# Column layers with a 512-column moving operand: two matmuls and two eviction halves in place of three matmuls

### What is the reference?

```python
# first block: gate columns of the attention's input, then the Fourier mixer
lqp, lkp = apply_rope(lqp, ang_a), apply_rope(lkp, ang_a)
...
out_lat = gated_out(y_a, y_b, lgate, w_out)
...
def fourier_mixer(h, w_in, w_out):
    b, l, _ = h.shape
    u, gate = jnp.split(h @ w_in, 2, axis=-1)
    ug = u.reshape(b, l, C_GROUPS, C_GROUP_DIM).astype(jnp.float32)
    f = jnp.fft.fft2(ug, axes=(1, 3), norm="ortho").real.astype(h.dtype)
    y = f.reshape(b, l, C_WIDTH) * jax.nn.silu(gate)
    return y @ w_out
# second block: queries over 256 memory rows
    q = (h @ w_q).reshape(bsz, length, MEM_HEADS, MEM_HEAD_DIM)
```

### What does the change do?

The high and the low part of an input now lie in one tensor, so that one moving operand of 512 columns holds both. For each group of 128 output columns there are two matmuls: high weights with 512 columns (into both halves of a bank) and low weights with the 256 high columns (added into one half). A group takes a whole bank, and a block all four. Where the banks are emptied, ScalarE copies one half, and VectorE adds the other half to that copy; for the gates ScalarE then applies SiLU in place. This is done for the gate (4 blocks), the Fourier input (16 blocks) and the memory queries (4 blocks). The side rate of the Fourier gate layer goes from 0.375 to 0.5 steps per k-step.

```diff
+def pe_wide_cols(c, L, x_name, both, x_turn=None, at={}, hi_first=True):
+
+    pe = c.pe
+    begin(pe, L)
+    for n, w in L.blocks:
+        banks = []
+        for j in range(w // P):
+            bank = yield from pe_bank(c, c.lin, (L.name, n, j))
+            banks.append(bank)
+        for k in range(L.K):
...
+            yield from pe.wait_ge(("low", L.name, i), ("low", x_name, k // 4))
+            hi, lo, x = c.w_parts[:, q, 0, 0:w], c.w_parts[:, q, 1, 0:w], both(k)
+            for j in range(w // P):
+                b, a = slice(j * P, (j + 1) * P), 0 if hi_first else 1
+                c.nc.tensor.matmul(pairs(banks[j][:, :]), hi[:, b], x, start=(k == 0), stop=False, skip_group_check=True)
+                mm = c.nc.tensor.matmul(banks[j][:, a * SEQ:(a + 1) * SEQ], lo[:, b], x[:, a, :], start=False,
+                                        stop=(k == L.K - 1), skip_group_check=True)
+                names = [("full", (L.name, n, j))] if k == L.K - 1 else []
...
+def a_first_halves(c, L, dst, ready=lambda b, j: (), func=None):
+
+    def out(b):
+        n, w = L.blocks[b]
+        for j in range(w // P):
+            key = (L.name, n, j)
+            yield from c.a.wait_ge(("full", key), *ready(b, j))
+            c.nc.scalar.copy(dst((n - L.n0) // P + j), c.bank[key][:, 0:SEQ]).then_inc(c.a_out.after(("half", key)), 1)
+        for j in range(w // P if func is not None else 0):
+            x = dst((n - L.n0) // P + j)
+            yield from c.a.wait_ge(("free", (L.name, n, j)))
+            c.nc.scalar.activation(x, x, func).then_inc(c.a_step.after(("done", (L.name, n, j))), 1)
+    return out
+
+
+def v_other_halves(c, L, dst):
+
+    def out(b):
+        n, w = L.blocks[b]
+        for j in range(w // P):
+            key, x = (L.name, n, j), dst((n - L.n0) // P + j)
+            yield from c.v.wait_ge(("half", key))
+            c.nc.vector.tensor_tensor(x, x, c.bank[key][:, SEQ:2 * SEQ], ALU.add).then_inc(c.v_out.after(("free", key)), 1)
+    return out
...
-    yield from pe_split_cols(c, X.gate0, "x", X.cols)
+    yield from pe_wide_cols(c, X.gate0, "x", X.both)
...
-        self.g_lin = Lin("f_g", W, C_WIDTH, 2 * C_WIDTH, kc=4, every=1, rate=0.375)
+        self.g_lin = Lin("f_g", W, C_WIDTH, 2 * C_WIDTH, kc=4, every=1, rate=0.5)
...
-    yield from pe_split_cols(c, X.g_lin, "f_x", X.cols, turn)
-    yield from pe_split_cols(c, X.u_lin, "f_F", X.transformed, at={3: lambda b: channels(b - 1) if b else nothing()})
+    yield from pe_wide_cols(c, X.g_lin, "f_x", X.both, turn)
+    yield from pe_wide_cols(c, X.u_lin, "f_F", X.transformed, hi_first=False,
+                            at={3: lambda b: channels(b - 1) if b else nothing()})
...
-    yield from pe_split_cols(c, X.q_lin, "mem_x", X.cols, turn, at=queries)
+    yield from pe_wide_cols(c, X.q_lin, "mem_x", X.both, turn, at=queries)
```

More of the change, by code:

```diff
@@ L230, in at_r, with pair_r @@
         return t[:, :]
+    def pair_r(self, whole, first, second, n):
+        step = second - first
+        return whole[:, first:first + 2 * step].rearrange("p (a x) -> p a x", a=2)[:, :, 0:n]
     def slot(self, load, *shape):
@@ L504, in pe_split_cols @@
                 yield from pe.aside()
+def pe_wide_cols(c, L, x_name, both, x_turn=None, at={}, hi_first=True):
[7 more added lines that the diff above has]
+        for k in range(L.K):
+            i = L.blocks.index((n, w)) * L.K + k
+            q = c.parts_at["pe"]
+            c.parts_at["pe"] = (q + 1) % BUFS
+            if x_turn is not None and i < L.K and k % 4 == 0:
+                for part in ((0, 1) if k == 0 else (k // 4 + 1,)):
+                    if part < L.K // 4:
+                        yield from x_turn(part)
+            yield from pe.wait_ge(("low", L.name, i), ("low", x_name, k // 4))
[6 more added lines that the diff above has]
+                names = [("full", (L.name, n, j))] if k == L.K - 1 else []
+                names += [("parts_used", (L.name, i))] if j == w // P - 1 else []
+                names += [("used", ("parts", L.name))] if j == w // P - 1 and i == L.last else []
+                if names:
+                    mm.then_inc(c.pe_full.after(*names), 1)
+            if k in at:
+                yield from at[k](i // L.K)
+            if k % L.every == L.every - 1:
+                yield from pe.aside()
@@ L1253, in __init__ @@
         self.xT = [c.at((4 + 8 * w) * K1, KD * SEQ) for w in range(2)]
-        self.parts = [[c.at_r((8 * w + 4 * a) * K1, KD * SEQ) for a in range(2)] for w in range(2)]
+        x_parts = c.at_r(0, 2 * KD * SEQ)
+        self.parts = [[x_parts[:, 0:KD * SEQ], x_parts[:, KD * SEQ:]], [c.at_r((8 + 4 * a) * K1, KD * SEQ) for a in range(2)]]
+        self.x_both = x_parts.rearrange("p (a x) -> p a x", a=2)
         self.gT = c.at(8 * K1, KD, SEQ)
@@ L1289, in rows, with both @@
         return self.parts[t // NT][a][:, k * SEQ + t % NT * P:k * SEQ + (t % NT + 1) * P]
-    def cols(self, a, k):
-        return self.parts[0][a][:, k * SEQ:(k + 1) * SEQ]
+    def both(self, k):
+        return self.x_both[:, :, k * SEQ:(k + 1) * SEQ]
     def cq_rows(self, a, k, t):
@@ L1350, in pe_attention @@
     pe.side.insert(0, idle(KV_STEPS))
-    yield from pe_split_cols(c, X.gate0, "x", X.cols)
+    yield from pe_wide_cols(c, X.gate0, "x", X.both)
     for name, src, _, nk, nt, _ in X.turns():
         yield from pe_turn(c, name, src, nk, nt, [("attn", "roped")])
-    yield from pe_split_cols(c, X.gate1, "x", X.cols)
+    yield from pe_wide_cols(c, X.gate1, "x", X.both)
     yield from pe.wait_ge(*X.turned())
@@ L1597, in v_attention @@
         Job(X.z_kv, z_out(X.z_kv), side=[steps(Q_STEPS, v_q_norms(c))]), Job(X.z_kvb, z_out(X.z_kvb)),
-        Job(X.gate0, nothing, side=[steps(KV_STEPS, v_kv_norms(c))], end=turns), Job(X.gate1, nothing),
+        Job(X.gate0, v_other_halves(c, X.gate0, lambda j: X.gT[:, j, :]), side=[steps(KV_STEPS, v_kv_norms(c))], end=turns),
+        Job(X.gate1, v_other_halves(c, X.gate1, lambda j: X.gT[:, 12 + j, :])),
         Job(X.wq_b, v_rows_tiles(c, X.wq_b, lambda t, n, w: X.qa[:, t, n:n + w], [0]))])
@@ L1735, in a_attention @@
         Job(X.z_kv, z_out(X.z_kv), side=[steps(Q_STEPS, a_q_norms(c))]), Job(X.z_kvb, z_out(X.z_kvb)),
-        Job(X.gate0, a_cols_act(c, X.gate0, lambda j: X.gT[:, j:j + 2, :], ACT.Silu), side=[steps(KV_STEPS, a_kv_norms(c))], end=turns),
-        Job(X.gate1, a_cols_act(c, X.gate1, lambda j: X.gT[:, 12 + j:14 + j, :], ACT.Silu)),
+        Job(X.gate0, a_first_halves(c, X.gate0, lambda j: X.gT[:, j, :], func=ACT.Silu), side=[steps(KV_STEPS, a_kv_norms(c))], end=turns),
+        Job(X.gate1, a_first_halves(c, X.gate1, lambda j: X.gT[:, 12 + j, :], func=ACT.Silu)),
         Job(X.wq_b, a_rows_tiles(c, X.wq_b, lambda t, n, w: X.qa[:, t, n:n + w], [1]))])
@@ L1933, in __init__ @@
         W = c.I["w_in_fourier"][0]
-        self.g_lin = Lin("f_g", W, C_WIDTH, 2 * C_WIDTH, kc=4, every=1, rate=0.375)
+        self.g_lin = Lin("f_g", W, C_WIDTH, 2 * C_WIDTH, kc=4, every=1, rate=0.5)
         self.u_lin = Lin("f_u", W, 0, C_WIDTH, kc=4, every=1, rate=0.375)
         self.o_lin = Lin("w_out_fourier", c.I["w_out_fourier"][0], 0, D, every=4, rate=2)
-        self.hr = [c.at_r(4 * K1, KD * SEQ), c.at_r(8 * K1, KD * SEQ)]
+        h_parts, F_parts = c.at_r(4 * K1, 2 * KD * SEQ), c.at_r(12 * K1, 13 * K1)
+        self.hr = [h_parts[:, 0:KD * SEQ], h_parts[:, KD * SEQ:]]
+        self.h_both = h_parts.rearrange("p (a x) -> p a x", a=2)
+        self.F_both = []
+        for k in range(KD):
+            lo, hi = k % 4 // 2 * D + k // 4 * 512 + k % 2 * SEQ, (KD + k) * SEQ
+            self.F_both.append(c.pair_r(F_parts, lo, hi, SEQ))
         self.xn = c.at(12 * K1, NT, D)
-        self.F_lo = c.at_r(12 * K1, KD * SEQ).rearrange("p (t d) -> p t d", t=2)
-        self.F_hi = c.at_r(16 * K1, KD * SEQ)
+        self.F_lo = F_parts[:, 0:KD * SEQ].rearrange("p (t d) -> p t d", t=2)
+        self.F_hi = F_parts[:, KD * SEQ:2 * KD * SEQ]
         self.hT = c.at(22 * K1, KD * SEQ)
@@ L1951, in __init__, with both, transformed @@
                           c.at_r(20 * K1, C_WIDTH // P * SEQ), c.at(14 * K1, 2, 512))
-    def cols(self, a, k):
-        return self.hr[a][:, k * SEQ:(k + 1) * SEQ]
+    def both(self, k):
+        return self.h_both[:, :, k * SEQ:(k + 1) * SEQ]
     def low_part(self, q):
         return self.F_lo[:, :, q * 512:(q + 1) * 512]
[L1960 to L1963, removed]
+    def transformed(self, k):
+        return self.F_both[k]
 SIDE = SEQ // 2 - 1
@@ L2072, in pe_channels @@
         key = ("dft", g)
-        yield from c.pe.wait_ge(("free", (X.u_lin.name, b * 512, g % 2 * 2)))
+        yield from c.pe.wait_ge(("free", (X.u_lin.name, b * 512, g % 2 * 2 + 1)))
         bank = yield from pe_bank(c, c.aux, key)
@@ L2179, in v_fourier @@
     yield from v_jobs(c, [
-        Job(X.g_lin, nothing, x_part),
-        Job(X.u_lin, nothing, at={5: lambda b: v_channels(c, X, 2 * b - 2) if b else nothing(),
```

(27 more changed lines are left out.)

### Where does the old version spend its time?

One profiled execution on the slowest core, in us unless ns is written; L12 is line 12 of the kernel. 1 busy time (PEld: TensorE's weight loads), 2 busy tenths in 40 slices (PEclk: granted clock), 3 DMA queues, 4 the chain that ended last, 5 costly groups with the idle time before them and its releaser, 6 DMA issues.

```text
span 3532.3 us, 38715 instructions
## 1 busy us (share of the span) xinstructions
PE 2586.3 (73%) x14916; PEld 1983.2 (56%) x14916; DVE 2629.2 (74%) x3725; ACT 977.1 (28%) x1747; POOL 1679.2 (48%) x2054
## 2 busy tenths in 40 slices
PE   7999999987799999969769999524444444444446
PEld 6877897556799997868547887401111111111112
DVE  8977887865666755569755545898878788888775
ACT  2255244233444444444135444000000000000000
POOL 7887787770000000004620000487876776776663
PEclk9999999999899999989889999866766766667678
DMA  9876676625366654545124535899999999999997
GB/s 373 327 259 232 236 237 214 237 101 188 115 227 236 216 190 167 191 157 178 53 103 158 185 128 177 337 422 422 421 422 422 422 422 422 421 422 422 422 422 329
DMA packets 278120, 974.29 MB, mean 276 GB/s; under 512 B 14640, under 2 KB 30640, under 8 KB 209072
## 3 DMA queue, kind: packets, MB, share of 16 engines
q0 software_dynamic: 76592, 551.58, 37.7%
q1 hardware_dynamic: 198992, 411.72, 33.5%
q10 hardware_dynamic: 2352, 8.52, 0.6%
HBM read 957.09 MB, written 14.68 MB: 275 GB/s over the span
## 4 chain that ended last, share of the span: by engine, by line
PE 33%; POOL 28%; DMA 19%; DVE 11%; issue 6%; ACT 2%; SPq 0%; another core or an unknown queue 0%; ACTq 0%; POOLq 0%; DVEq 0%
POOL ring L3420 6%; DMA ring<-in_peer_v,arena 5%; DMA ring<-in_peer_u,arena 5%; PE lin L491 5%; PE lin L494 5%; PE lin L493 5%; DMA arena<-in_peer_v,arena 4%; PE lin L454 4%; PE lin L456 4%; PE lin L455 4%; POOL arena L3420 3%; PE lin L3186 3%; DMA phases<-scratch 2%; DMA arena<-in_peer_u,arena 2%; POOL scratch L952 2%
## 5 line engine op out<-in xcount | busy, mean ns | idle before, releaser
L412 DVE TENSOR_TENSOR weight_parts<-ring,weight_parts 128x512 fp32r<-128x512 f32 (+2 forms) x1010 | 703.3, 708 | 468.2 <-ACT weight_parts L400 462.6
L400 ACT CAST weight_parts<-ring 128x512 fp32r<-128x512 f32 (+2 forms) x1010 | 610.9, 611 | 778.0 <-PE lin L456 386.0
L3186 PE MATMUL lin<-ring,scratch 128*128 128x512 f32 x512 | 356.6, 861 | 429.0 <-DMA ring<-in_peer_v,arena 366.1
L491 PE MATMUL lin<-parts,weight_parts 128*128 128x256 f32 x1984 | 571.3, 288 | 12.0 <-DVE weight_parts L412 11.8
L493 PE MATMUL lin<-parts,weight_parts 128*128 128x256 f32 x1984 | 563.5, 284 | 0.0
L494 PE MATMUL lin<-parts,weight_parts 128*128 128x256 f32 x1984 | 563.4, 284 | 0.0
L3186 PEld LDWEIGHTS lin<-ring,scratch 128*128 128x128 f32 x512 | 138.3, 284 | 644.7 <-issue 574.5
L454 PE MATMUL lin<-weight_parts,parts 128*128 128x512 f32 (+2 forms) x1124 | 437.0, 389 | 41.5 <-DVE weight_parts L412 30.3
L3335 DVE CUSTOM_DVE_ANT_0 ring<-ring,arena 128x2048 f32<-128x2048 f32 x170 | 387.6, 2289 | 103.9 <-DMA ring<-in_peer_u,arena 98.0
L3420 POOL DMA_INDIRECT ring<-in_peer_u,arena x170 | 293.4, 1726 | 309.4 <-DVE arena L3208 226.8
L455 PE MATMUL lin<-weight_parts,parts 128*128 128x512 f32 (+2 forms) x1124 | 428.7, 381 | 0.0
(11 more groups left out here) (296 smaller groups left out, 4136.7 us busy)
## 6 DMA issues: line engine op xcount, KB each, us to landing
ring<-in_ada_w SPq DMA_DIRECT2D x96, 1024.0 KB, 8.6
ring<-in_w_in_fourier SPq DMA_DIRECT2D x64, 1024.0 KB, 8.1
ring<-in_w_kv_mem SPq DMA_DIRECT2D x32, 1024.0 KB, 8.9
ring<-in_w_in_attn SPq DMA_DIRECT2D x32, 1024.0 KB, 5.6
ring<-in_w_out_fourier SPq DMA_DIRECT2D x16, 2048.0 KB, 8.3
ring<-in_w_in SPq DMA_DIRECT2D x24, 1024.0 KB, 5.2
ring<-in_w_out_attn SPq DMA_DIRECT2D x8, 2048.0 KB, 8.3
ring<-in_w_out SPq DMA_DIRECT2D x8, 2048.0 KB, 8.3
```

Of the source, the lines that this page charges most:

```text
L400: c.nc.scalar.copy(c.w_parts[:, q, 0, 0:w], c.slot(load, L.kc, w)[:, k % L.kc, :]).then_inc(c.a_high.after(("high", L.name, i)), 1)
L412: c.nc.vector.tensor_tensor(c.w_parts[:, q, 1, 0:w], c.slot(load, L.kc, w)[:, k % L.kc, :], c.w_parts[:, q, 0, 0:w].bitcast(F32), ALU.subt ...
L491: c.nc.tensor.matmul(o, hi[:, b], rhs(0, k), start=(k == 0 and j % 2 == 0), stop=False, skip_group_check=True)
L3186: mm = nc.tensor.matmul(X.sums[t][b][:, :], c.diag[:, X.diag_of(t, k), :], X.buf_of[t, 1, k][:, b * 512:(b + 1) * 512], start=(k == PE_ROW ...
```

### What were the times without the change?

| what | value |
|---|---|
| median of 3 runs | 3530.7 us |
| profiled execution | 3533.64 us |
| its span | 3532.3 us |
| TensorE busy | 2586.3 us (73%) |
| VectorE busy | 2629.2 us (74%) |
| ScalarE busy | 977.1 us (28%) |
| GpSimd busy | 1679.2 us (48%) |
| the three matmul lines of column layers | 1984 each, 571.3, 563.5 and 563.4 us busy |
| mean granted TensorE clock | 0.862 |

### What was predicted before the run?

The prediction took TensorE to bound the Fourier input. A stall of about 1.9 us against 0.8 won loses 1.1 us a block, 20 x 1.1 = 22 us over Fourier input and memory queries: 3552 us, range 3535 to 3572.

### Did it help?

Run time went up by 0.72%.

The kernel takes 3553.95 us after the change (median of 4 runs, 3553.68 to 3555.63), against 3530.41 us for the kernel before in the same comparison: a ratio of 1.0072, with a 95% interval of 1.0059 to 1.0085. It is slower by 23.5 us.

The account below looks back on a forecast made before the run.

Parts of the forecast that it names:

- TensorE bounds the Fourier input: Fourier input: TensorE is busy for all 40 of 40 us, VectorE for 26.4 and ScalarE for 18.2.
- the saving is 0.7 to 0.85 us a block: Per block of 64 groups: three matmuls (357 to 360 ns) become 346 ns, saving 0.7 to 0.85 us.
- a block's end costs about 1.9 us: Block boundary: the next block's first matmul waits for the last eviction, leaving TensorE idle about 1.9 us.
- the net loss is 1.1 us a block: Each Fourier input and memory query block: about 1.9 us idle against 0.8 won, a loss near 1.1 us.
- The memory queries' four blocks: Memory queries: four of the 20 blocks that count, each losing 1.1 us, put at 4.4 us.
- the rest of VectorE's and ScalarE's new work is hidden: Apart from the block-end stall, VectorE's and ScalarE's extra work was to add no time.
- the gate counts for nothing: Gate's four blocks: a loss of 4 to 5 us disappears in TensorE's 12.6 us wait for x near 800 us.
- The way to the other side: Cheaper narrow matmul behind a wide one, stall under 0.6 us: 0.5 us won per block, near 3520 us; faster: 0.10.

### Why was the prediction right?

The main cause of the slower time is TensorE's wait at every block's start for the last of four evictions, because a block now holds all four banks. In the Fourier input TensorE was idle for 2.8 us before the change and 26.2 us after it, and the stage grew by 18.0 us, from 412.5 to 430.5, where the medians of the whole kernel differ by 23.5. With the same matmuls and the same evictions, but the banks awaited one at a time, TensorE was idle for 11.7 us and the stage took 414.0 us.

- **That TensorE bounds the Fourier input, so that matmul time saved there is time saved: right.** With the wide matmul split in two again and all else as changed, the stage took 438.7 us in place of 430.5 and the kernel 3568.41 us in place of 3553.95.
- **That the saving is 0.7 to 0.85 us a block: somewhat too large.** Layers that have only matmuls of 512 columns run at 227 ns each, and the prediction added 119 for 256 more. In the Fourier input a wide and a narrow matmul together take 350.6 ns (a mean over 958 groups), where three narrow ones took 359.9: 9.3 ns, 0.60 us a block. The layout of the operand has no part in it: with 512 neighbouring columns a pair took 349.9 ns. The Trainium skill, "TensorE: Matmul & The Clock Gate", section "Back-to-back issue gap", gives 518 cycles for 512 columns and 262 for 256 as the gap of an isolated matmul at 2.4 GHz; an estimate from that page is 325 ns for the pair and 327.5 for three narrow ones, a saving of 2.5 ns. The traces do not agree: both forms are slower, and the saving is larger.
- **That a block's end costs about 1.9 us: nearly right.** By the trace, the Fourier input lost 18.0 us although its 16 blocks saved 16 x 0.60 = 9.5, so that a boundary costs 27.5 / 16 = 1.7 us. The order was as foretold: ScalarE's weight cast (0.63 us), VectorE's low part (0.69), then four adds. They took 1.41 us in a row (1.34 of them on the chain), 0.35 each where 0.42 was assumed. The copies on ScalarE (four in 1.25 us) were off the chain: VectorE's own weight part ended later than the first of them.
- **That the net loss is 1.1 us a block: right in the Fourier input**, 18.0 / 16 = 1.1, with some luck: both terms were too large by 0.1 to 0.25 us, and the errors cancel. **The memory queries' four blocks**, put at 4.4 us, **cost less**: their own stretch grew by 2.5 us (123.2 against 120.7). From there to the end of the trace it is 2.7 us more, but most of that is not theirs: with the queries as before and only the Fourier input changed, 2.4 us of it are there too (1444.1 against 1441.7 us). So the traces show 20.5 of the 22 us that were foretold for these two layers; the measured medians differ by 23.5.
- **That the rest of VectorE's and ScalarE's new work is hidden: largely shown.** With only the Fourier input changed and its banks awaited one at a time, all the added copies and adds remain and the kernel took 3534.28 us against 3529.12, 5 us over (0 to 8 by the interval), of which the trace shows 2.9 in the stage.
- **That the gate counts for nothing: borne out by the traces, but the reason given holds for some executions only.** A loss of 4 to 5 us was to disappear in a wait of 12.6 us for x, which GpSimd reloads late. The gate's layers grew by 8.6 us (108.2 against 99.6). Yet from the gate's first matmul to the first of the Fourier input it is 441.3 us after the change and 440.0 with the gate alone put back, and the kernel then took 3554.08 us, no less than with the whole change. In the traces of before and after, the chain that ended last runs through GpSimd's work and the reload of x, past the gate: x landed at 806.5 and 805.7 us. In all six experiments x landed at 791 to 797 us, and the chain runs through the gate's matmuls. TensorE's waits of this kind add up to 15.1 us before, 3.4 after the change, and 3.7 with the gate put back. So the wait is no fixed reserve, and what takes up the gate's loss without it was not isolated. With only the gate and the memory queries changed the kernel was 9.7 us slower than before (5 to 13), of which the trace places 2.5 in the queries and 2.3 in unchanged code behind them, so a small cost of the gate is not excluded.
- **The way to the other side** (a narrow matmul behind a wide one at its share of the pace, and a stall under 0.6 us) failed on both: 350.6 ns a pair, and 1.7 us a boundary.

The profile had the cause in one place, the banks. The Trainium skill, "Perfetto Trace Analysis", section "Optimizing Tensor Performance", says that independent matmul groups should rotate through different PSUM banks, so that the emptying of one overlaps the next group's matmuls. This case's traces agree: with two of four banks in reserve TensorE was idle for 2.8 us in the stage, with none in reserve for 26.2.

What stays open: awaiting the banks one at a time in all three places gave back 16.5 of 18.0 us in the Fourier input, but the kernel's median came down by 11 us only, to 3542.86 (14 us by the ratios to the kernel before). The execution that was profiled was the fastest of seven, at 3535.07, and does not show where the other runs spend the difference. Nor is the profile of the kernel before a typical yardstick: it holds the wait of 12.6 us for x, and its stretch from the gate to the Fourier input is 4.6 to 6.6 us longer than in two other traces with the old gate.

### What carries over to other kernels?

Before a larger matmul is paid for with PSUM banks, count the banks that are left while a block is emptied: here 0.60 us a block was won on TensorE's pace, and 1.7 us lost at each boundary where no bank was in reserve. Where a block must hold all banks, take each one just before its first matmul; that alone brought the stage from 430.5 to 414.0 us. And read the length of an eviction off the order of the evicting engines: the weight work queued ahead of the first add (0.63 + 0.69 us) was as long as the four adds.

### What was not expected of the hardware?

A matmul of 256 columns and one of 512 in turn take 350.6 ns, where each kind among its like takes 120 and 227: 4 ns more than the sum, with the operand in two pieces or in one. And the time at which GpSimd's work lets the reload of x start is no constant of the kernel: it was 797 us in the trace of before, 791 in that of after, and between 782 and 787 in the six experiments, with the same code for GpSimd in all of them. So a wait behind it is not a reserve to count on.
